# Mixture-of-experts decoder step on one core: the token gather with x as the stationary operand, an eighth 2 MB weight buffer in place of LN2's parameters, and two buffers by turns for w2

## The chip, the core and the metric

The kernel runs on one NeuronCore of a Trainium2 chip, as one launch. The metric is device time in microseconds, from the start of the program to its end. All matrices lie in the chip's HBM; the core has five engines that run their own instruction streams and meet at semaphores: PE (matmul), ACT, DVE, POOL (elementwise work of different kinds), and SP, which in this kernel does nothing but start DMA transfers.

## What is computed

One layer for 256 prompt tokens and 64 sample tokens (T = 320, D = 1024): a token mixer (the head), a LayerNorm, a mixture of experts, a second LayerNorm. Cut to what matters:

```
y  = layer_norm(ALPHA * x + token_mix(x), ln1_g, ln1_b)
y  = layer_norm(ALPHA * y + moe(y),       ln2_g, ln2_b)

def moe(x):                            # 32 experts, every token goes to 4 of them
    logits = x @ w_r + b_r
    top_v, top_e = top_k(logits, 4);  gate = softmax(top_v)
    for each expert e, for the tokens that chose it:
        h   = x_e @ w1[e] + b1[e]      # w1[e]: 1024 x 2048 float32, 8 MB
        g   = min(h[:, :1024], 7);  lin = clip(h[:, 1024:], -7, 7)
        act = g * sigmoid(1.702 * g) * (lin + 1)
        y  += gate_e * (act @ w2[e] + b2[e])   # w2[e]: 1024 x 1024 float32, 4 MB
```

The experts' weights are 32 x 12 MB, 403 MB in all, each read once.

## The kernel before, in words

**Head.** Up to about 350 us the token mixer runs with its weights in a ring of 1 MB slots. Then come the first LayerNorm, the router and the ranks of the tokens in their experts (lines 1655 to 1693). Every expert has 64 slots (CAP); further passes would follow if one had more tokens.

**The expert stage** runs pair by pair (`pair`, line 1744, on PE; 809 on ACT; 1259 on DVE): 16 pairs of an even (par = 0) and an odd expert (par = 1). Each expert passes PE as follows.

- *Up product* (line 1768): h = xg.T @ w1 in float32, eight chunks k of 128 input channels, four 512-wide products for each; a float32 product is two instructions in the trace. Two chunks use up one 2 MB weight buffer, so w1 takes four of them.
- *Gather for the next pair* (`gather_rows`, 1699): a 0/1 matrix `pick` (token x slot) is the stationary operand, the tokens' rows the moving one, 512 channels wide. The rows are split in two float32r parts, x_hi and x_lo, and there are three token tiles of 128, 128 and 64 rows, so a half of the channels is six products. The result lies slot by channel; ACT copies it to `xrow`, PE turns it to channel by slot with four transposes (`gather_turn`, 1707), and ACT writes it to `xg` with LayerNorm 1's scale and bias (`gathered`, 800). Half 0 is gathered after the even expert's up product, half 1 after the odd one's; half 0 is turned behind the second gather, half 1 at the end of the pair.
- *Activation*: DVE clips (`gm`, `lin`), ACT does Silu (`sg`), DVE multiplies (`act_s`), PE transposes it (1786), ACT copies it to `actT`.
- *Down product* (1813): eight 512-wide products for each of the two 2 MB halves of w2. The result is copied to `ypair` by ACT and DVE, and the pair's sum over experts (`combine_part`, 1734) is done between the chunks of the next pair's first up product.

**The weight buffers** lie in the memory of the ring: six of 2 MB (`big`), four for w1 and two for w2, and a seventh (`spare`) that holds the second half of w2 of the odd experts. SP issues the loads in a fixed order (lines 449 to 493): `others` loads w1 and the first half of w2 of expert e, each as soon as PE has finished with what the same buffer held for expert e - 1 (`slot_free`, `up_done`); `last` loads the second half of w2 of expert e + 1 once `y_done` shows that expert e - 1's output is finished. SP waits for one semaphore at a time, so a load stands behind all those before it. Seven loads (lines 464 to 475) are issued before PE starts the experts.

**LN2's parameters** (`ln2`, and `g2s`, `b2ln` for the sample tokens) are loaded by POOL's queue in the head (597) and kept to the end. The end (1338 to 1376) adds the last pair's parts, takes the second LayerNorm, and writes the outputs.

Of the kernel before, what the change touches and what calls it, by code (L numbers as in the profile page):

```python
# [24 lines left out]
P = 128  # L25
# [80 lines left out]
FREED = BIGS - 2  # L106
# [5 lines left out]
def build(nc, a, o):  # L112

    ctx = ExitStack()
    with ctx:
# [15 lines left out]
        def small(name, shape, dt=F32):  # L131
# [34 lines left out]
        x1T = at("x1T", [P, KD, T], rD)  # L166
        pick = at("pick", [P, 3, 2, CAP], rD, F32R)
        pickg = at("pickg", [P, 3, 2, CAP], rD + 1536)
        xrow = at("xrow", [P, D], rD + 3072)
# [11 lines left out]
        ln2 = at("ln2", [P, 2, D], rE + 12288)  # L181
        b2s = at("b2s", [3 * NE, D], rE + 20480, BF16)
# [4 lines left out]
        b1s = at("b1s", [3 * NE, 2 * D], rF, BF16)  # L187
        g2s = at("g2s", [P, HALF], rF + 8192)
        b2ln = at("b2ln", [P, HALF], rD + 7168)
        ypair = at("ypair", [P, D], rF + 4096)  # L190
# [5 lines left out]
        gm, sg, lin = (at(n, [P, 512], rG + 2048 * i) for i, n in enumerate(("gm", "sg", "lin")))  # L196
# [7 lines left out]
        hT_lo = at("hT_lo", [P, KD, T], rJ, F32R)  # L204
        xg = at("xg", [P, KD, 2, CAP], rJ)
        act_s = at("act_s", [P, 512], rJ + 4096)
        quads = at("quads", [P, T], rJ + 4096)
# [10 lines left out]
        spare = at("spare", [P, BIG], rH + 2048)  # L218
# [45 lines left out]
        late = small("late", [1, PASSES - 1])  # L264
# [6 lines left out]
        spare_full = sem("spare_full")  # L271
        slot_free = sem("slot_free")
# [21 lines left out]
        norm2_ready = sem("norm2_ready")  # L294
# [7 lines left out]
        x_halved, x_split, last_split, rows_done, rows_copied = (sem(n) for n in (  # L302
            "x_halved", "x_split", "last_split", "rows_done", "rows_copied"))
# [85 lines left out]
        PAIRS = NE // 2  # L389
        LAST_PARTS = (4, 0, 1, 2, 3)  # L390
# [3 lines left out]
        def norm_half(link, buf, tt, side, g, b):  # L394

            r, c = slice(0, ROWS[tt]), slice(HALF * side, HALF * side + HALF)
            v = buf[r, tt, c]
            link(nc.vector.scalar_tensor_tensor(out=v, in0=v, scalar=mv[r, tt, 0:1], in1=g[r, c],
                                                op0=ALU.subtract, op1=ALU.mult))
            return nc.vector.scalar_tensor_tensor(out=v, in0=v, scalar=rstd[r, tt:tt + 1], in1=b[r, c],  # L400
                                                  op0=ALU.mult, op1=ALU.add)

# [8 lines left out]
        def _(sp):  # L411
# [22 lines left out]
            def load(e, par, j):  # L434
# [8 lines left out]
                if par and j == BIGS - 1:  # L443
                    dst, full_sem = spare[:, :], spare_full
# [4 lines left out]
            def last(q, e, par):  # L449

                sp.wait_ge(y_done, q * NE + e - 1)
                load(bass.ds(e, 1), par, BIGS - 1)

            def others(q, e, par):

                before = q * NE + e - 1
                for j in range(BIGS - 1):
                    if j == W1_BIGS - 1:
                        sp.wait_ge(up_done, before + 1)
                    else:  # L460
                        sp.wait_ge(slot_free, before * FREED + (j if j < W1_BIGS else j - 1) + 1)
# [19 lines left out]
            others(0, NE - 3, 1)  # L481
            last(0, NE - 2, 0)
            others(0, NE - 2, 0)
            others(0, NE - 1, 1)
            last(0, NE - 1, 1)
            sp.wait_ge(npass_ready, 1)
            passes = sp.value_load(npass[0:1, 0:1], min_val=1, max_val=PASSES)
            with sp.If(passes > 1):
                with sp.Fori(1, passes) as q:
                    with sp.Fori(1, PAIRS + 1) as i:  # L490
                        for par in range(2):
                            others(q, 2 * i - 2 + par, par)
                            last(q, 2 * i - 2 + par, par)

            sp.wait_ge(y_left, 1)
# [13 lines left out]
        def _(pool):  # L509
# [87 lines left out]
            for i, w in enumerate(("ln1_g", "ln1_b", "ln2_g", "ln2_b")):  # L597
                pool.dma_start((ln1, ln2)[i // 2][:, i % 2, :], rows(a[w])).then_inc(ln_in, 16)
# [16 lines left out]
            for tt in (2, 0):  # L615
                r = slice(0, ROWS[tt])
                pool.wait_ge(x_halved, TILE_ORDER.index(tt) + 1)
                if tt == 0:
                    pool.wait_ge(x1_left, 3)
                pool.tensor_tensor(x_lo[r, tt, :], x[r, tt, :], x_hi[r, tt, :].bitcast(F32), ALU.subtract)\  # L620
                    .then_inc(x_split, 1)
# [8 lines left out]
        def _(act):  # L630
# [143 lines left out]
            def halve(tt):  # L774
# [4 lines left out]
                act.copy(x_hi[r, tt, :], x[r, tt, :]).then_inc(x_halved, 1)  # L779
# [15 lines left out]
            def rows_gathered(g, h):  # L795

                act.wait_ge(rows_done, 2 * g + h + 1)
                act.copy(xrow[:, HALF * h:HALF * h + HALF], ps[:, XG + h, :]).then_inc(rows_copied, 1)

            def gathered(g, h):  # L800

                act.wait_ge(xg_done, 2 * g + h + 1)
                for k in range(4 * h, 4 * h + 4):
                    ins = act.activation(xg[:, k, :, :].rearrange("p e c -> p (e c)"),  # L804
                                         ps[:, XG + h, P * (k % 4):P * (k % 4) + P], ACT.Identity,
                                         bias=gb1[:, 1, k:k + 1], scale=gb1[:, 0, k:k + 1])
                ins.then_inc(xg_ready, 1)

            def pair(q, i):
                for par in range(2):  # L810
                    e = (q * NE + 2 * i) + par
                    act.wait_ge(gm_ready, e + 1)
                    act.activation(sg[:, :], gm[:, :], ACT.Silu, scale=SW_ALPHA).then_inc(sg_ready, 1)  # L813
                    rows_gathered(q * (PAIRS + 1) + i + 1, par)
# [3 lines left out]
                    if par == 1:  # L818
                        gathered(q * (PAIRS + 1) + i + 1, 0)
                    act.wait_ge(y_done, e + 1)  # L820
                    act.copy(ypair[CAP * par:CAP * par + CAP, 0:512], ps[0:CAP, YB, :]).then_inc(y_left_out, 1)  # L821
                gathered(q * (PAIRS + 1) + i + 1, 1)

            for h in range(2):
                rows_gathered(0, h)
                gathered(0, h)
            act.wait_ge(lg_ready, 1)
            act.activation(ge[:, :, :], ge[:, :, :], ACT.Exp).then_inc(ge_ready, 1)
            act.wait_ge(ln_in, 64)
            for i, to in enumerate((g2s, b2ln)):  # L830
                for h in range(2):
                    r = slice(64 * h, 64 * h + 64)
                    act.copy(to[r, :], ln2[r, i, HALF * h:HALF * h + HALF]).then_inc(norm2_ready, 1)
# [5 lines left out]
            with act.If(passes > 1):  # L839
                with act.Fori(1, passes) as q:  # L840
                    for h in range(2):
                        rows_gathered(q * (PAIRS + 1), h)
# [13 lines left out]
        def _(dve):  # L856
# [301 lines left out]
            dve.wait_ge(ln_in, 64)  # L1158
# [51 lines left out]
            def last_lower(h):  # L1210

                c = slice(HALF * h, HALF * h + HALF)
                dve.tensor_tensor(x_lo[:, 1, c], x[:, 1, c], x_hi[:, 1, c].bitcast(F32), ALU.subtract)\
                   .then_inc(last_split, 1)

            dve.wait_ge(x_halved, 3)
# [22 lines left out]
            def choose(e, par):  # L1239

                dve.tensor_copy(sel[:, par, :], selcol[:, bass.ds(e, 1)].broadcast_to([3 * NE, CAP]))\
                   .then_inc(sel_ready, 1)

# [15 lines left out]
            def pair(q, i, first=False):  # L1259

                n = q * PAIRS + i
                dve.wait_ge(rows_done, 2 * (q * (PAIRS + 1) + i + 1))
# [21 lines left out]
                for par in range(2):  # L1284
# [8 lines left out]
                    dve.scalar_tensor_tensor(out=act_s[:, :], in0=lin[:, :], scalar=1.0, in1=sg[:, :],  # L1293
# [12 lines left out]
            for par in range(2):  # L1306
                choose(par, par)
# [3 lines left out]
            link(dve.tensor_scalar(late[:, :], thr[:, :], cmax[:, 0:1], None, ALU.is_lt))  # L1311
            link(dve.tensor_reduce(cmax[:, 1:2], late[:, :], AX.X, ALU.add))
            dve.tensor_scalar(npass[:, :], cmax[:, 1:2], 1.0, None, ALU.add).then_inc(npass_ready, 1)
            dve.wait_ge(npass_ready, 1)
# [11 lines left out]
            with dve.If(passes > 1):  # L1326
                with dve.Fori(1, passes) as q:
                    dve.wait_ge(rows_done, q * (2 * PAIRS + 2))
# [38 lines left out]
            dve.wait_ge(norm2_ready, 4)  # L1367
# [12 lines left out]
        def _(pe):  # L1380
# [313 lines left out]
            for key, n in TILES.items():  # L1694
                if n >= len(TILES) - 8:
                    pe.wait_ge(*copied(*key))
# [183 lines left out]
```

## Time and profile before

| | us |
|---|---|
| three runs | 1312.07 median (1308.16 to 1313.53) |
| profiled execution, first to last instruction (span) | 1313.0 |
| head, up to the first product of the gather | 361.0 |
| from there to the last down product's end | 931.7 |
| sums, LayerNorm 2 and outputs | 20.3 |
| busy: PE / DVE / ACT / POOL | 1250.1 / 395.9 / 275.5 / 212.8 |

The page gives no time of the profiled execution apart from its span, so the span is what sums stand against; it lies 0.9 us above the median of the runs.

PE's "busy" time includes its waiting in a pipeline of modelled ends, so 95% is not 95% of PE's peak. The granted clock (PEclk) is PE's clock as a share of 2.4 GHz: 1.0 is 2.4 GHz and 0.5 is 1.2 GHz.

### The profile page before, as it was taken

The numbers are of one execution on the slowest core, as the hardware profiler recorded it, in microseconds if no ns is written. First come the engines' busy times: TensorE is split into PE (matmuls) and PEld (weight loads), VectorE is DVE, ScalarE is ACT, GpSimd is POOL, SyncE is SP. The second block draws the span as 40 slices with busy tenths as digits, with TensorE's granted clock in tenths as the row PEclk, the third lists the DMA queues.
The fourth block names the chain that finished last, engine by engine and source line by source line (L and its number), as shares of the span: only waits on it lengthen the run. The fifth ranks groups of instructions, "written<-read, shape, count | busy, mean of one in ns | idle before, by whom it ended". The sixth has DMA issues, their size and how long they took to land.

```text
span 1313.0 us, 16020 instructions
## 1 busy us (share of the span) xinstructions
PE 1250.1 (95%) x6448; PEld 646.5 (49%) x6448; DVE 395.9 (30%) x748; ACT 275.5 (21%) x460; POOL 212.8 (16%) x98
## 2 busy tenths in 40 slices
PE   7999999999999999999999999999999999999995
PEld 7989889999833333333333333333333333333332
DVE  3553482365841121202112121212112121211215
ACT  3434443333331010111101011110101011110102
POOL 5665167765400000000000000000000000000000
PEclk9999999999979999999999999999999999999998
DMA  9554675745859999999999999999999999999992
GB/s 325 181 169 135 209 239 175 217 136 198 308 230 418 426 427 430 427 428 430 427 429 430 426 430 428 427 430 429 426 430 428 427 430 427 429 429 427 429 428 85
DMA packets 76955, 464.82 MB, mean 354 GB/s; under 512 B 5137, under 2 KB 43589, under 8 KB 52240
## 3 DMA queue, kind: packets, MB, share of 16 engines
q1 hardware_dynamic: 75328, 459.18, 85.8%
q0 software_dynamic: 1520, 5.12, 1.2%
q8 instruction: 26, 0.43, 0.1%
q14 instruction: 9, 0.07, 0.0%
q10 hardware_dynamic: 72, 0.03, 0.0%
HBM read 461.52 MB, written 2.90 MB: 354 GB/s over the span
## 4 chain that ended last, share of the span: by engine, by line
PE 71%; DMA 22%; DVE 3%; ACT 2%; POOL 1%; issue 1%; SPq 0%; DVEq 0%; ACTq 0%
PE ps L1768 24%; DMA big<-in_w 22%; PE ps L1409 17%; PE ps L1813 11%; PE ps L1727 5%; PE ps L1391 3%; PE ps L1420 2%; PE ps L1713 2%; PE ps L1496 1%; PE ps L1786 1%; PE ps L1515 1%; PE ps L1720 1%; POOL ring_lo L559 1%; PE ps L1793 1%; PE ps L1763 0%
## 5 line engine op out<-in xcount | busy, mean ns | idle before, releaser
L1768 PE MATMUL ps<-big,xg 128*64 128x512 f32 x2048 | 468.6, 599 | 27.1 <-DMA big<-in_w 27.0
L1768 PEld LDWEIGHTS ps<-big,xg 128*64 128x64 f32 x2048 | 138.3, 137 | 321.9 <-issue 254.2
L559 POOL TENSOR_TENSOR ring_lo<-ring,w_hi 128x2048 fp32r<-128x2048 f32 x39 | 185.7, 4769 | 110.4 <-ACT w_hi L642 110.3
L1813 PE MATMUL ps<-big,actT 128*64 128x512 f32 x768 | 171.6, 596 | 2.0
L611 POOL TENSOR_TENSOR yacc<-yacc,ln 128x512 f32<-128x512 f32 x1 | 1.6, 1646 | 947.1 <-ACT yacc L850 947.1
L813 ACT ACTIVATE sg<-gm 128x512 f32<-128x512 f32 x32 | 20.2, 631 | 540.1 <-DVE gm L1288 540.1
L1288 DVE TENSOR_SCALAR gm<-ps 128x512 f32<-128x512 f32 x32 | 22.1, 692 | 316.1 <-PE ps L1768 316.1
L1813 PEld LDWEIGHTS ps<-big,actT 128*64 128x64 f32 x768 | 53.1, 137 | 105.3 <-issue 92.3
L1257 DVE TENSOR_TENSOR yacc<-ps,yacc 128x512 f32<-128x512 f32 x75 | 51.9, 692 | 150.8 <-PE ps L1727 142.4
L1248 DVE COPY ypair<-ps 64x512 f32<-64x512 f32 x32 | 22.2, 694 | 237.1 <-PE ps L1813 237.1
L642 ACT CAST w_hi<-ring 128x2048 fp32r<-128x2048 f32 x39 | 74.0, 1899 | 49.1 <-PE ps L1409 33.4
L1727 PE MATMUL ps<-ypair,pickT 128*128 128x512 f32 x128 | 71.2, 642 | 0.0
L1409 PE MATMUL ps<-xT_hi,w_hi 128*128 128x320 f32 x384 | 65.7, 314 | 2.0 <-DVE w_hi L895 2.0
L1409 PE MATMUL ps<-xT_hi,ring_lo 128*128 128x320 f32 x384 | 64.7, 311 | 1.2 <-POOL ring_lo L559 1.2
L1409 PE MATMUL ps<-xT_lo,w_hi 128*128 128x320 f32 x384 | 65.1, 312 | 0.0
L821 ACT COPY ypair<-ps 64x512 f32<-64x512 f32 x32 | 18.5, 579 | 209.5 <-PE ps L1813 209.5
L1409 PEld LDWEIGHTS ps<-xT_hi,w_hi 128*128 128x128 f32 x384 | 59.1, 191 | 2.3 <-issue 2.1
L1409 PEld LDWEIGHTS ps<-xT_hi,ring_lo 128*128 128x128 f32 x384 | 58.7, 189 | 1.7 <-POOL ring_lo L559 1.7
L1409 PEld LDWEIGHTS ps<-xT_lo,w_hi 128*128 128x128 f32 x384 | 59.3, 191 | 0.0
L1813 PE MATMUL ps<-spare,actT 128*64 128x512 f32 x256 | 57.6, 592 | 0.0
L804 ACT ACTIVATE xg<-ps,gb 128x128 f32<-128x128 f32 x136 | 51.1, 459 | 6.5 <-PE ps L1713 5.2
L1391 PE MATMUL ps<-x_hi,pick 128*128 128x512 f32 (+1 forms) x102 | 48.4, 475 | 0.0
(300 smaller groups left out, 1113.1 us busy)
## 6 DMA issues: line engine op xcount, KB each, us to landing
big<-in_w SPq DMA_DIRECT2D x176, 2048.0 KB, 23.0
spare<-in_w SPq DMA_DIRECT2D x16, 2048.0 KB, 24.4
ring<-in_w_in SPq DMA_DIRECT2D x24, 1024.0 KB, 6.2
ring<-in_cache_mem_k SPq DMA_DIRECT2D x4, 1024.0 KB, 5.4
ring<-in_cache_mem_v SPq DMA_DIRECT2D x4, 1024.0 KB, 6.3
ring<-in_w_a_out SPq DMA_DIRECT2D x4, 1024.0 KB, 9.8
ring<-in_w_o SPq DMA_DIRECT2D x4, 1024.0 KB, 4.9
ring<-in_w_mk SPq DMA_DIRECT2D x2, 1024.0 KB, 5.4
```

Source lines behind the costliest of these rows:

```text
L559: pool.tensor_tensor(ring_lo[:, SLOTS[key] % HR, :], slot(*key), w_hi[:, SPLITS.index(key) % 2, :].bitcast(F32), ALU.subtract)\
L642: act.copy(w_hi[:, i % 2, :], slot(*key)).then_inc(w_high, 1)
L804: ins = act.activation(xg[:, k, :, :].rearrange("p e c -> p (e c)"), ps[:, XG + h, P * (k % 4):P * (k % 4) + P], ACT.Identity, bias=gb1[:, ...
L1248: dve.tensor_copy(ypair[row:row + CAP, HALF:D], ps[CAP:2 * CAP, YB, :]).then_inc(y_right_out, 1)
L1257: dve.tensor_tensor(total(t), ps[:, O0 + t % 2, :], total(t), ALU.add).then_inc(part_added, 1)
L1391: ins = pe.matmul(out, lhsT, rhs, start=(k == 0), stop=(k == last))
L1409: ins = pe.matmul(out, w[:, k, cols], rhs[x_part][:, k, :], start=(step + k == 0), stop=(step == 2 and k == nk - 1))
L1420: return pe.matmul(out, src[:, k, tokens], w[:, k, :], **flags)
L1713: ins = pe.transpose(ps[:, XG + h, P * k:P * k + P], every_other, ident[:, :])
L1727: return pe.matmul(out, pickT[:, P * tt:P * tt + P], ypair[:, HALF * dh:HALF * dh + HALF], start=True, stop=True)
L1768: ins = pe.matmul(ps[CAP * hh:CAP * hh + CAP, b, :], xg[:, k, par, :], big[:, w1_big, SLOT * kk + 512 * p:SLOT * kk + 512 * p + 512], star ...
L1813: ins = pe.matmul(ps[CAP * dh:CAP * dh + CAP, YB, :], actT[:, kk, j, :], w[:, kk, 512 * dh:512 * dh + 512], start=False, stop=(j == 1 and ...
```

## The change

1. **Gather.** x is stationary and `pick` moves: each of the eight channel chunks is a group of six products with a stationary 128 x 128 piece of x_hi or x_lo (64 rows in the third tile) and 128 moving columns (two experts by 64 slots). The result already lies channel by slot, so `xrow`, its copies on ACT and the transposes are gone. `x_hi` and `x_lo` are written in chunk order, so their writers on ACT, POOL and DVE read with a stride of two elements. Half 0 still follows the even expert's up product and half 1 the odd one's; ACT writes both halves to `xg` during the odd expert's down product.
2. **The first gather** goes chunk by chunk into four banks, with the first bias product ahead of it instead of two products whose result nobody uses (`keep_clock`); DVE and ACT write the first four chunks by turns; the second half is gathered after chunk 1 of the first up product.
3. **Buffers.** `spare_b` is an eighth buffer. w2 of the even experts goes to two `big` buffers, of the odd ones to `spare_b` and `spare_a`, both halves with one expert's lead. Eight loads come before PE starts.
4. **LN2's parameters** are loaded by SP after the last up product (six transfers), into a weight buffer that is free by then.
5. Moves without a cost of their own: `b1s`, `quads`, `x1T`, `ypair` lie elsewhere; Silu writes in place.

```diff
-            def gather_rows(g, h):
-                pe.wait_ge(pick_ready, g + 1)
-                contract(ps[:, XG + h, :],
-                         [(pick[0:ROWS[tt], tt, :, :].rearrange("p e s -> p (e s)"),
-                           part[0:ROWS[tt], tt, HALF * h:HALF * h + HALF])
-                          for tt in range(3) for part in (x_hi, x_lo)]).then_inc(rows_done, 1)
-            def gather_turn(g, h):
...
+            def gather_chunk(k, out):
+                return contract(out, [(part[0:ROWS[tt], tt, P * k:P * k + P],
+                                       pick[0:ROWS[tt], tt, :, :].rearrange("p e s -> p (e s)"))
+                                      for tt in range(3) for part in (x_hi, x_lo)])
+            def gather_half(h):
+                for k in range(4 * h, 4 * h + 4):
+                    ins = gather_chunk(k, ps[:, XG + h, P * (k % 4):P * (k % 4) + P])
+                return ins
+            def gather(g, h):
+                pe.wait_ge(pick_ready, g + 1)
+                gather_half(h).then_inc(xg_done, 1)
...
-                    gather_rows(g + 1, par)
+                        if par == 0 and first and k == 1:
+                            pe.wait_ge(last_split, 2)
+                            gather_half(1).then_inc(xg_done, 1)
+                    gather(g + 1, par)
-                    if par == 1:
-                        gather_turn(g + 1, 0)
...
-                gather_turn(g + 1, 1)
-            keep_clock(ps[:, XG, :], 2)
+            up_bias(0, 0)
...
+            pe.wait_ge(pick_ready, 1)
+            for k, b in enumerate(FIRST_BANKS):
+                gather_chunk(k, ps[:, b, 0:P]).then_inc(xg_done, 1)
```

The loads on SP (the first eight, and the rule for the rest):

```diff
-            def last(q, e, par):
-                sp.wait_ge(y_done, q * NE + e - 1)
-                load(bass.ds(e, 1), par, BIGS - 1)
-            def others(q, e, par):
-                before = q * NE + e - 1
-                for j in range(BIGS - 1):
...
+            def up_weights(q, e, par):
+                before = q * NE + e - 1
+                for j in range(W1_BIGS):
+                    if j == W1_BIGS - 1:
+                        sp.wait_ge(up_done, before + 1)
+                    else:
+                        sp.wait_ge(slot_free, before * (W1_BIGS - 1) + j + 1)
+                    load(bass.ds(e, 1), par, j)
+            def down_weights(q, e, par):
+                before = q * NE + e - 1
+                for j in range(W1_BIGS, BIGS):
+                    sp.wait_ge(half_done if j == W1_BIGS else y_done, before)
+                    load(bass.ds(e, 1), par, j)
             sp.wait_ge(*full(*last_use("wm", 1)))
             for j in range(2):
                 load(slice(0, 1), 0, j)
+            load(slice(1, 2), 1, W1_BIGS)
...
             with sp.Fori(0, PAIRS - 2) as i:
                 for par in (1, 0):
-                    e = 2 * i + 2 - par
-                    others(0, e, par)
-                    last(0, (i + 1) * 2 + (1 - par), 1 - par)
+                    up_weights(0, 2 * i + 2 - par, par)
+                    down_weights(0, 2 * i + 3 - par, 1 - par)
...
+            up_weights(0, NE - 3, 1)
+            down_weights(0, NE - 2, 0)
+            for e in (NE - 2, NE - 1):
+                up_weights(0, e, e % 2)
+            down_weights(0, NE - 1, 1)
...
+            sp.wait_ge(up_done, passes * NE)
+            for i, w in enumerate(("ln2_g", "ln2_b")):
...
+                sp.dma_start(ln2[:, i, :], rows(a[w])).then_inc(ln2_in, 16)
```

Where the order of the instructions moves: PE at the end of a pair, from the last gather product of the odd expert on. Before:

```order
L1391 MATMUL ps<-x_lo,pick 128x512
L1713 MATMUL ps<-ident,xrow 128x128 x4
L1786 MATMUL ps<-ident,act_s 128x128 x4
L1793 MATMUL ps<-ident,pickg 128x128 x2
L1793 MATMUL ps<-ident,pickg 128x64
L1720 MATMUL ps<-b1s,sel 64x512 x4
L1813 MATMUL ps<-big,actT 64x512 x8
L1813 MATMUL ps<-spare,actT 64x512 x8
L1713 MATMUL ps<-ident,xrow 128x128 x4
```

And with the change, from the same place:

```order
L1406 MATMUL ps<-pick,x_lo 128x128
L1797 MATMUL ps<-ident,act_s 128x128 x4
L1804 MATMUL ps<-ident,pickg 128x128 x2
L1804 MATMUL ps<-ident,pickg 128x64
L1732 MATMUL ps<-b1s,sel 64x512 x4
L1822 MATMUL ps<-spare_b,actT 64x512 x8
L1822 MATMUL ps<-spare_a,actT 64x512 x8
```

Both groups of transposes of `xrow` (ahead of those of `act_s`, and behind the down product) are gone; the first row stands for the last of 6 gather products before and of 24 after; both halves of the odd expert's w2 now come from spare buffers.

SP's queue of transfers at the change from the head to the experts, before (`in_w` is w1 or w2, each row 2 MB a piece):

```order
L420 DMA ring<-in_w_o 128x8x256 x4
L445 DMA big<-in_w 128x4096 x3
L445 DMA spare<-in_w 128x4096
L445 DMA big<-in_w 128x4096 x3
L476 UNCONDITIONAL_BRANCH
```

With the change:

```order
L429 DMA ring<-in_w_o 128x8x256 x4
L454 DMA big<-in_w 128x4096 x2
L454 DMA spare_b<-in_w 128x4096
L454 DMA big<-in_w 128x4096
L454 DMA spare_a<-in_w 128x4096
L454 DMA big<-in_w 128x4096 x3
L488 UNCONDITIONAL_BRANCH
```

Ahead of the loop stand eight loads where there were seven: the first half of expert 1's w2 has come in, third in the queue.

## Rows read from the trace of the kernel before

**Rows 1.** The page: span.

```profile
span 1313.0 us, 16020 instructions
```

**Rows 2.** Stretch: us, busy us (instructions) by engine, PEclk, DMA share, GB/s.

```profile
1100.00:1200.00 100.00, 96.01 (x418) 33.26 (x420) 21.36 (x46) 13.91 (x30) 0.00 (x0) 1.00 1.01 429
```

**Rows 3.** Chain that ended last, late in the experts and after: start us, us, what.

```profile
1139.30 24.46 DMA big<-in_w
...
1197.92 24.58 DMA big<-in_w
...
1222.54 3.65 PE ps L1768 x16
...
1281.83 1.79 PE ps L1391 x6
...
1285.80 6.90 PE ps L1813 x32
...
1293.43 0.89 issue
...
1301.32 0.67 DVE yacc L1368
```

**Rows 4.** The same chain in pair 1, where no load is waited for.

```profile
423.57 0.68 PE ps L1713 x4
...
443.15 1.80 PE ps L1391 x6
...
468.36 1.79 PE ps L1391 x6
...
479.21 0.68 PE ps L1713 x4
```

**Rows 5.** PE in order of time, the gather's 64-row products: start us, us, instructions.

```profile
444.22 0.50 PE L1391 MATMUL ps<-x_hi,pick 64*128 64x512 f32 x1
444.56 0.39 PE L1391 MATMUL ps<-x_lo,pick 64*128 64x512 f32 x1
```

**Rows 6.** PE in the head, stationary 128 columns changing at each product.

```profile
347.80 1.12 PE L1420 MATMUL ps<-w_hi,hT_lo 128*128 128x256 f32 x8
348.76 1.12 PE L1420 MATMUL ps<-ring_lo,hT_hi 128*128 128x256 f32 x8
```

**Rows 7.** PE in the head, 128 moving columns: transposes, and float32 products.

```profile
150.61 3.71 PE L1550 MATMUL ps<-ident,ring 128*128 128x128 f32 x32
92.72 0.71 PE L1504 MATMUL ps<-wsT,vn 128*128 128x128 f32 x4
93.36 0.43 PE L1505 MATMUL ps<-bd,vn 64*128 64x64 f32 x2
93.72 0.71 PE L1504 MATMUL ps<-wsT,vn 128*128 128x128 f32 x4
```

**Rows 8.** Stretches at the start of the experts, as rows 2.

```profile
362.00:364.00 2.00, 2.00 (x8) 0.69 (x6) 0.28 (x2) 0.38 (x1) 0.00 (x0) 0.50 0.02 8
372.00:374.00 2.00, 2.00 (x12) 1.04 (x12) 0.00 (x0) 1.20 (x4) 0.00 (x0) 1.00 0.00 0
```

**Rows 9.** PE in order of time, the first expert.

```profile
360.99 0.47 PE L1391 MATMUL ps<-x_hi,pick 128*128 128x512 f32 x1
365.29 0.77 PE L1391 MATMUL ps<-x_hi,pick 128*128 128x512 f32 x1
368.43 3.66 PE L1768 MATMUL ps<-big,xg 128*64 128x512 f32 x8
378.11 7.04 PE L1768 MATMUL ps<-big,xg 128*64 128x512 f32 x32
389.14 1.13 PE L1786 MATMUL ps<-ident,act_s 128*128 128x128 f32 x4 [2.20 <-DVE act_s L1293]
```

**Rows 10.** SP in order of time: the first loads that wait for a buffer.

```profile
374.83 3.78 SPq L445 DMA_DIRECT2D big<-in_w  x2
```

**Rows 11.** DMA issues: KB each, median us from issue to landing.

```profile
ln<-in_ln_b POOLq DMA_DIRECT2D x2, 512.0 KB, 8.2
```

More of the change, by code:

```diff
@@ L105 @@
 W1_BIGS = 4
-FREED = BIGS - 2
 FIRST_BIG = (NH - 4) % HR // 2
@@ L217, in build @@
         mtmp = at("mtmp", [P, 2, T], rK)
-        spare = at("spare", [P, BIG], rH + 2048)
+        spare_a = at("spare_a", [P, BIG], rH + 2048)
+        late = r0 + EXPERT_BIGS[0] * BIG * 4
+        ln2 = at("ln2", [P, 2, D], late)
+        g2s = at("g2s", [P, HALF], late + 8192)
+        b2ln = at("b2ln", [P, HALF], late + 10240)
         ident = small("ident", [P, P])
@@ L263, in build @@
         cmax = small("cmax", [1, 2])
-        late = small("late", [1, PASSES - 1])
+        over = small("over", [1, PASSES - 1])
         npass = small("npass", [1, 1], I32)
@@ L270, in build @@
         big_full = [sem(f"big_full{i}") for i in range(BIGS)]
-        spare_full = sem("spare_full")
-        slot_free = sem("slot_free")
+        spare_full = [sem(f"spare_full{i}") for i in range(2)]
+        slot_free, half_done = sem("slot_free"), sem("half_done")
         bank_full = [sem(f"bank_full{i}") for i in range(8)]
@@ L491, in _ @@
                         for par in range(2):
-                            others(q, 2 * i - 2 + par, par)
-                            last(q, 2 * i - 2 + par, par)
+                            up_weights(q, 2 * i - 2 + par, par)
+                            down_weights(q, 2 * i - 2 + par, par)
+            sp.wait_ge(up_done, passes * NE)
+            for i, w in enumerate(("ln2_g", "ln2_b")):
+                for h in range(2):
+                    half = a[w][HALF * h:HALF * h + HALF]
+                    sp.dma_start((g2s, b2ln)[i][64 * h:64 * h + 64, :],
+                                 half.unsqueeze(0).broadcast_to([64, HALF])).then_inc(ln2_in, 16)
+            for i, w in enumerate(("ln2_g", "ln2_b")):
+                sp.dma_start(ln2[:, i, :], rows(a[w])).then_inc(ln2_in, 16)
             sp.wait_ge(y_left, 1)
@@ L792, in _, with spread @@
             halve(1)
[L795 to L798 removed]
+            def spread(k, chunk):
+                return act.activation(xg[:, k, :, :].rearrange("p e c -> p (e c)"), chunk, ACT.Identity,
+                                      bias=gb1[:, 1, k:k + 1], scale=gb1[:, 0, k:k + 1])
             def gathered(g, h):
[L802 removed]
+                act.wait_ge(xg_done, 2 * g + h + 4)
                 for k in range(4 * h, 4 * h + 4):
[L804 to L806 removed]
+                    ins = spread(k, ps[:, XG + h, P * (k % 4):P * (k % 4) + P])
                 ins.then_inc(xg_ready, 1)
@@ L1835, in _ @@
                 with pe.Fori(1, passes) as q:
-                    pe.wait_ge(xg_ready, q * (2 * PAIRS + 2))
+                    pe.wait_ge(xg_ready, q * (2 * PAIRS + 2) + 1)
                     for h in range(2):
-                        gather_rows(q * (PAIRS + 1), h)
-                    for h in range(2):
-                        gather_turn(q * (PAIRS + 1), h)
+                        gather(q * (PAIRS + 1), h)
                     with pe.Fori(0, PAIRS) as i:
```

148 lines of the change are left out of this document (65 added, 83 removed).

## The prediction

> **What bounds the kernel now.** I read the stretches first, then the chain of waits from its end backwards, then PE in order of time at the start of the experts. The span is 1313.0 us [rows 1]; the median of the runs is 0.9 below it, and I sum against the span and take 0.9 off at the end. In the stretches of the expert stage the DMA engines are busy all the time (share 1.01, 429 GB/s) at a granted PE clock of 1.00 [rows 2]. In the chain PE waits once per pair for a load: one lands at 1139.30 + 24.46 = 1163.76, the next such at 1197.92 + 24.58 = 1222.50 [rows 3]. A pair is 12 loads of 2 MB, so a load takes 58.74 / 12 = 4.895 us. PE alone would need 479.21 - 423.57 = 55.64 us for a pair [rows 4]. So the loads set the pace, by 3.1 us per pair.
>
> But not at the end. The last load that PE waits for lands at 1222.50; what follows it is PE's own work up to 1285.80 + 6.90 = 1292.70, 70.2 us [rows 3]. That load is the last quarter of w1 of expert 29 (70.2 us are one pair and 14.5 us of the pair before). The rest of the span, 20.3 us, is sums and LayerNorm 2.
>
> Two sums therefore compete for the end of the last down product. **By the loads:** 1222.50, moved by what the stream of loads gains, and then PE's 70.2 us with their changes. **By PE:** its start in pair 1, 423.57 + 0.68 = 424.25 [rows 4], and 15 pairs of its own. Before, the second gives 424.25 + 15 x 55.64 = 1258.9, 34 us short of the first. The change lengthens it.
>
> **The eighth buffer: 0.** Count the loads up to expert 29's last quarter of w1. Before: 7 ahead of the stage, 28 rounds of 6, and 4, which is the 179th; 172 of them are issued as buffers come free. After: 8 ahead, 28 rounds of 6, and 4, the 180th; again 172. The new buffer brings the first half of expert 1's w2 in early, and that half now stands ahead of w1 in every round, so the load that PE waits for has as many before it as it had. Only the very last loads come 4.9 us earlier, and PE has its own work in front of them. If the count were wrong, the gain would be one load, 4.9 us; I keep 0 to -4.9.
>
> **The gather in the steady state.** It removes, per pair, two halves of six products (1.80 and 1.79 us) and two groups of transposes (0.68 each) [rows 4]: 4.95 us. It adds 48 products of 128 moving columns with a new stationary operand for each. No row of before shows such a float32r product, so I build it from the nearest.
> - A pass of 512 columns at 2.4 GHz is 0.213 us. Six of them are 1.28, and the half takes 1.80: 0.52 us are weight loads that aren't hidden. The two 64-row products start 0.34 apart [rows 5], 0.127 more than the pass; four such make the 0.52: into the half, into the 64-row tile, inside it, and out of it.
> - Where the load is hidden, the spacing of products with 128 new stationary columns is 0.96 / 8 = 0.12 us, at 256 columns [rows 6]. I take 0.12 at 128 columns too: the load is then the longer part.
> - So a chunk is 3 x 0.12 + 3 x (0.053 + 0.127) = 0.90, a half h = 4 x 0.90 + 0.13 = 3.7 us, against 1.8.
> - Bounds: transposes with 128 new columns run at 3.71 / 32 = 0.116 apart, so h = 2.8; float32 products of the same widths and the same change between 128 and 64 rows take 1.00 us for six (92.72 to 93.72) [rows 7], so h = 4.0. Beyond the rows, were every load unhidden, h = 24 x 0.18 + 0.13 = 4.45. My value lies between the first two ends and nearer to the second, whose alternation of 128 and 64 rows the gather shares.
>
> A pair of PE's own work is then 55.64 - 4.95 + 2 x 3.7 = 58.1 us, almost the loads' 58.74. The gather also fills PE's wait for the activation behind each up product; 1.8 us of it and what follows filled that already, since the chain goes through PE there without a gap, so the longer gather gains nothing back. ACT loses the two `xrow` copies and DVE nothing; neither is on the path.
>
> **The start of the experts.** PE's clock was granted 0.50 from 362 to about 372 us, then 1.00 [rows 8]. Before, the gather began at 360.99, the first up product at 368.43; its end was 378.11 + 7.04 = 385.15, and PE then stood idle 2.20 us until 389.14, because DVE, held up by the softmax, was late with the activation [rows 9]. After, the first bias product fills the place ahead of the gather. A half at half clock took 368.43 - 365.29 = 3.14; less 6 x 384 columns at 1.2 GHz (0.32 each) that is 1.22 per chunk. With the clock as before: one chunk at full clock (to 361.9), three at 1.22 (365.6), up-product chunk 0 at 3.66 for eight instructions (369.2), chunk 1 with the clock coming back (372.5), the second half of the gather 3.7 (376.2), the other six chunks 48 x 0.215 + 0.3 (386.8), a gather of 3.7, and the activation's transposes at 390.5, 1.4 later than before. With the clock at 1.00 throughout they come at 386.1, 3.0 earlier. The softmax's ACT work now comes ahead of the second half's copies, so DVE's late activation goes in both cases. The loads: the first that waits for a buffer was issued at 374.83 and the second at 374.83 + 3.78 - 0.33 = 378.3 [rows 10]; now at 372.5 and 379.6, or at 368.1 and 375.2 with the clock up. I take PE's start g = 0 (from 1.4 later to 3 earlier) and the stream's gain s = 1 (from 1.4 later to 4 earlier).
>
> **The end.** After 1222.50 PE has three halves and three groups of transposes: out go 1.79 + 0.68 + 0.68 + 1.80 + 1.79 + 0.68 = 7.42, in come 3 x 3.7 = 11.1: +3.7. Behind the last down product the transposes go too; there the chain has 0.89 us of PE's issue at 1293.43 [rows 3], of which I count 0.5 as gained (0 to 0.9). LN2's parameters: SP can issue six transfers once the last up product is done, at 1281.83; the same kind landed 8.2 us after its issue [rows 11], and DVE needs them at 1301.32 [rows 3]. With the queue of the last weights before them they are there by about 1292; 9 us to spare, price 0. SP has nothing behind them until the outputs.
>
> **The sum.** By the loads: 1292.7 - 1 + 3.7 = 1295.4. By PE: 424.25 + 15 x 58.1 = 1295.8. The later holds: +3.1, less 0.5 at the end, +2.6 on a span of 1313.0: 1315.6, or 1314.7 against the median. That is no change, since a difference under 0.5% (6.6 us) can't be told from none here.
>
> PE's sum weighs 30 h, the loads' 3 h. Under h = 3.7 the loads decide and the time hardly moves with h (h = 2.8: 1292.7, span 1312.5). Over it each tenth of a microsecond in h costs 3 us.
>
> A place where the skill gives another price: the Trainium skill, "TensorE: Matmul & The Clock Gate", section "Back-to-back issue gap", puts a sustained stream of weight load and 128-column product at about 81 ns each. That would be an estimate of h = 1.9 and a pair of 54.6 us, so the loads would decide, 1292.7 - 1 + 5.8 - 7.4 - 0.5, a time of some 1309. No row of before has float32r products this narrow; the nearest that has loads as wide stand 0.116 and 0.12 apart, so I give it one chance in ten, inside "no change".
>
> **Rivals.**
> 1. *PE becomes the bound: slower.* Place: the gather behind both up products of every pair. Mechanism: more of the 48 weight loads stand bare, because a pass of 0.053 us can't cover a load of 0.127. It decides from h = 3.85, where PE's sum is 4.5 above mine. At h = 4.0 [rows 7] a pair is 58.7 and the end 1304.6, a span of 1324.4, 1323.5 against the median; at h = 4.45 a pair is 59.6 and the time 1337. For it: the gather's own rows show bare loads at the 64-row tile, and four chunks meet that tile where a half met it once. Against it: the head's stationary operands change with each product without a gap. Chance 0.31.
> 2. *The eighth load counts in full, and the narrow gather is cheap: faster.* If the 172 don't hold and the loads gain 4.9, with s = 4 and h = 2.8: 1292.7 - 4.9 - 4 + 1.0 - 0.5 = 1284.3, a span of 1304.6, 1303.7 against the median. PE's sum allows it (424.25 + 15 x 56.3 = 1268.6). For it: the DMA engines stand idle between 362 and 374 [rows 8], time for two loads more. Against it: the count, and that it needs a low h too. Chance 0.19.
> 3. *No change by any route,* mine and the skill's 1309: 0.50, with a range of its own from 1307 to 1319.
>
> Range: from the faster rival to between the slower one's two times, 1304 to 1332. Faster by over 0.5%: 0.19; within: 0.50; slower: 0.31.
>
> **What would show it.** The groups by line: 24 gather products per half in 3.7 us (2.8 or 4.0 would show the ends). The chain: if the loads still decide, a load per pair stands in it, with the last one for expert 29; if PE does, it runs through PE alone from pair 1 on and the DMA share of the stretches falls under 1. The first wait: SP's first load of the loop before 374.8. The end: from the last up product to the end no wait for LN2's parameters. I am wrong if h lies outside 2.8 to 4.0, or if the load waited for last moves by more than 4 us.

## The result, and the profile after

The changed kernel takes 1351.05 us (median of four runs, 1339.46 to 1356.02) against 1310.15 before (the three runs above and one more): a ratio of 1.0287, 95% interval 1.0256 to 1.0318. It is slower, and outside the predicted range. The profiled run took 1346.79 us. The medians here and below leave out executions in a slower state, of which three turned up (2150.42 us at a granted clock of 0.551 in the padded version below, 4460.29 in the sorted one and 5507.85 in the kernel before, both at 1.00), and what put them there is open.

The page of the changed kernel: PE's busy time and share, the granted clock in 40 slices, the DMA engines in the same slices, the chain's shares by engine, and the loads' time from issue to landing. The last row is the same time in the kernel before.

```profile
span 1344.7 us, 16860 instructions
PE 1310.2 (97%) x6920; PEld 720.8 (54%) x6920; DVE 396.4 (29%) x750; ACT 251.2 (19%) x420; POOL 211.8 (16%) x96
PEclk9999999999898999999999999999889999999888
DMA  9553676546689999999999999999989999999862
PE 94%; DVE 2%; ACT 2%; POOL 1%; issue 1%; DMA 0%; ACTq 0%; DVEq 0%
big<-in_w SPq DMA_DIRECT2D x160, 2048.0 KB, 12.7
...
big<-in_w SPq DMA_DIRECT2D x176, 2048.0 KB, 23.0
```

The chain holds no load any more (0%): PE is the bound from the first pair to the last, and a load lands 12.7 us after its issue, where it took 23.0 before. The clock's row falls under nine tenths of full speed in slices 11 and 13 (the first gather and the first experts), in 29 and 30 and from 38 on; in slice 30 the DMA row falls with it, to 8: where PE is slow, the DMA engines have time to spare.

The chain of the changed kernel, start us, us, what: first where the clock is up, then late in the run. L1406 is the gather, L1797 and L1804 the transposes of the activation and of `pickg`, L1732 the bias, L1822 the down product.

```profile
507.84 3.83 PE ps L1406 x24
...
535.16 3.83 PE ps L1406 x24
538.99 0.68 PE ps L1797 x4
539.66 0.42 PE ps L1804 x3
540.09 0.55 PE ps L1732 x4
540.64 6.87 PE ps L1822 x32
...
566.25 3.83 PE ps L1406 x24
...
1247.17 4.27 PE ps L1406 x24
1251.44 1.06 PE ps L1797 x4
1252.50 0.72 PE ps L1804 x3
1253.22 0.99 PE ps L1732 x4
1254.22 8.37 PE ps L1822 x32
```

The same five steps take 12.35 us in the upper place and 15.41 in the lower. The granted clock of short stretches says why (the column before the last two is PEclk):

```profile
1246.00:1250.00 4.00, 4.00 (x25) 2.62 (x21) 2.08 (x4) 0.63 (x1) 0.00 (x0) 1.00 0.97 414
1250.00:1254.00 4.00, 4.00 (x18) 2.89 (x19) 0.49 (x1) 1.47 (x4) 0.00 (x0) 0.54 1.04 442
1254.00:1256.00 2.00, 2.00 (x8) 0.71 (x6) 0.00 (x0) 1.93 (x6) 0.00 (x0) 0.50 0.98 418
1256.00:1258.00 2.00, 2.00 (x8) 0.52 (x6) 0.00 (x0) 0.00 (x0) 0.00 (x0) 0.72 0.96 410
1258.00:1262.00 4.00, 4.00 (x22) 1.26 (x20) 0.00 (x0) 0.00 (x0) 0.00 (x0) 1.00 0.79 336
...
656.00:658.00 2.00, 2.00 (x13) 1.12 (x14) 0.49 (x1) 1.47 (x4) 0.00 (x0) 0.59 1.00 426
...
500.00:600.00 100.00, 99.58 (x484) 41.64 (x482) 18.35 (x37) 10.73 (x24) 0.00 (x0) 1.00 1.01 428
900.00:1000.00 100.00, 100.00 (x432) 38.34 (x429) 19.97 (x43) 8.42 (x18) 0.00 (x0) 0.91 0.96 406
```

Near the end of this gather the clock is granted at half (1.2 GHz), and it comes back to 2.4 GHz in the wide products of the down product. PE is busy for the whole of each short stretch, as far as its modelled ends show; there was no idle time before the fall. The same happens at the end of 12 of the 32 gathers in the pairs, or within 1 us behind it: three times from 390 to 455, once at 656, four times from 922 to 1018 and four times from 1222 to 1319. In 11 of the 12 it catches the four transposes of the activation, which take 1.06 us in place of 0.68; the fall at 656 comes just behind them.

Inside a gather, PE in order of time (start us, us, engine, line):

```profile
1247.37 0.27 PE L1406 MATMUL ps<-pick,x_hi 128*128 128x128 f32 x1
1247.49 0.27 PE L1406 MATMUL ps<-pick,x_lo 128*128 128x128 f32 x1
1247.69 0.32 PE L1406 MATMUL ps<-pick,x_hi 64*128 64x128 f32 x1
1247.86 0.27 PE L1406 MATMUL ps<-pick,x_lo 64*128 64x128 f32 x1
1248.06 0.33 PE L1406 MATMUL ps<-pick,x_hi 128*128 128x128 f32 x1
1248.22 0.28 PE L1406 MATMUL ps<-pick,x_lo 128*128 128x128 f32 x1
```

Between 128-row products it is 0.11 to 0.12 us from start to start; from 128 rows to 64 it is 0.20, then 0.17, and back again 0.20, 0.16.

And the chain's marks of the start and the end of the sum: the first gather, the first up product of pair 1, the last down product.

```profile
360.27 6.68 PE ps L1406 x24
...
429.27 3.43 PE ps L1780 x16
...
1317.92 7.27 PE ps L1822 x32
```

So the 31.7 us between the two spans split without a rest. Pair 1 starts at 429.27, not 424.25 [rows 4]: +5.0. Fifteen pairs last until 1317.92 + 7.27 = 1325.19, that is 895.9 against 868.45: +27.5. From there to the end it is 19.5, not 20.3: -0.8. A pair at full clock takes 566.25 - 507.84 = 58.41 us; fifteen of them are 876.2, so 19.7 us of the 895.9 are the clock, about 2 us for each of the ten falls from pair 1 on.

### The profile page after: what moved, and what is told of

It is laid out like the page before. It is cut to its first block, busy times and chain, and to the rows that moved or that the text cites. A ratio compares the mean times of both kernels' runs of the same rounds, so it can differ in the third digit from the quotient of the medians.

```text
span 1344.7 us, 16860 instructions
## 1 busy us (share of the span) xinstructions
PE 1310.2 (97%) x6920; PEld 720.8 (54%) x6920; DVE 396.4 (29%) x750; ACT 251.2 (19%) x420; POOL 211.8 (16%) x96
## 4 chain that ended last, share of the span: by engine, by line
PE 94%; DVE 2%; ACT 2%; POOL 1%; issue 1%; DMA 0%; ACTq 0%; DVEq 0%
PE ps L1780 33%; PE ps L1822 17%; PE ps L1424 17%; PE ps L1406 10%; PE ps L1739 5%; PE ps L1797 2%; PE ps L1435 2%; PE ps L1742 1%; PE ps L1732 1%; PE ps L1511 1%; PE ps L1530 1%; POOL ring_lo L578 1%; PE ps L1775 1%; PE ps L1804 1%; ACT actT L833 0%
## 5 line engine op out<-in xcount | busy, mean ns | idle before, releaser
L1780 PE MATMUL ps<-big,xg 128*64 128x512 f32 x2048 | 461.9, 596 | 0.0
L1780 PEld LDWEIGHTS ps<-big,xg 128*64 128x64 f32 x2048 | 144.0, 137 | 289.4 <-issue 286.9
L1406 PE MATMUL ps<-pick,x_hi 128*128 128x128 f32 (+1 forms) x408 | 121.9, 315 | 0.8 <-DVE pick L1253 0.8
L1822 PE MATMUL ps<-big,actT 128*64 128x512 f32 x512 | 116.4, 608 | 2.3 <-ACT actT L833 2.3
L831 ACT ACTIVATE gm<-gm 128x512 f32<-128x512 f32 x32 | 20.2, 632 | 517.6 <-DVE gm L1301 517.6
L1406 PE MATMUL ps<-pick,x_lo 128*128 128x128 f32 (+1 forms) x408 | 108.0, 281 | 0.0
L1406 PEld LDWEIGHTS ps<-pick,x_hi 128*128 128x128 f32 (+1 forms) x408 | 78.2, 192 | 45.3 <-issue 28.0
L1406 PEld LDWEIGHTS ps<-pick,x_lo 128*128 128x128 f32 (+1 forms) x408 | 80.0, 196 | 0.0
L1822 PEld LDWEIGHTS ps<-big,actT 128*64 128x64 f32 x512 | 37.1, 141 | 76.2 <-issue 75.6
L1822 PE MATMUL ps<-spare_b,actT 128*64 128x512 f32 x256 | 64.6, 651 | 0.0
## 6 DMA issues: line engine op xcount, KB each, us to landing
big<-in_w SPq DMA_DIRECT2D x160, 2048.0 KB, 12.7
```

The lines of the kernel that those rows point to most:

```text
L1406: ins = pe.matmul(out, lhsT, rhs, start=(k == 0), stop=(k == last))
L1780: ins = pe.matmul(ps[CAP * hh:CAP * hh + CAP, b, :], xg[:, k, par, :], big[:, w1_big, SLOT * kk + 512 * p:SLOT * kk + 512 * p + 512], star ...
L1822: ins = pe.matmul(ps[CAP * dh:CAP * dh + CAP, YB, :], actT[:, kk, j, :], w[:, kk, 512 * dh:512 * dh + 512], start=False, stop=(j == 1 and ...
```

## The experiments

Theory 1: the new gather alone does it, by making PE the bound and by letting the clock fall. Rival: the buffers, the order of the loads or LN2's late load crowd the transfers. In each ratio the other side is the kernel before on the same chip; "clock" is the mean granted clock of the profiled execution (0.969 for the changed kernel).

**Old gather, the rest of the change kept** (old_gather). The other half of the change by itself:

```diff
+        xrow0 = at("xrow0", [P, HALF], rD + 7168)
+        xrow1 = at("xrow1", [P, HALF], rF + 7680)
...
-                    gather(g + 1, par)
+                    gather_rows(g + 1, par)
...
+                    if par == 1:
+                        gather_turn(g + 1, 0)
...
+                gather_turn(g + 1, 1)
```

> The changed kernel with the old gather put back (pick stationary, rows of x moving, then transposes); the eighth buffer, the order of the loads and LN2's late load stay as in the changed kernel. Theory 1 (the new gather alone made the kernel slower: it makes TensorE the bound, 58.35 us a pair at full clock against 55.64, and in some 12 of 32 gathers the granted clock falls to 0.5 behind it): PE waits for one load a pair again, mean granted clock 0.985 to 0.995, time 1305 to 1316 us. Rival (the eighth buffer, the order of the loads or LN2's late load slow it, by crowding the transfers): 1335 to 1352 us, and a clock that falls now and then.

Measured: 1312.58 us, ratio 1.0007 (0.9991 to 1.0023), clock 0.991. A load per pair stands in the chain again, the last at 1196.03 + 24.57 = 1220.60. The eighth buffer, the order and LN2's late load together make no difference that these runs can tell, as predicted.

**New gather alone** (new_gather), its first gather included, in the kernel before with its seven buffers:

```diff
-                    gather_rows(g + 1, par)
+                    gather(g + 1, par)
...
-                    if par == 1:
-                        gather_turn(g + 1, 0)
```

> The kernel before with only the gather changed; seven buffers, the old order of the loads, LN2's parameters loaded early. Theory 1 (the gather alone): 1335 to 1355 us, mean granted clock 0.960 to 0.978, no load waited for behind pair 1. Rival (buffers and loads): 1305 to 1316 us, clock 0.985 to 0.995.

Measured: 1351.09 us, ratio 1.0301 (1.0269 to 1.0334), clock 0.965. That is the whole of the loss; the rival falls. Its trace has 12 falls of the clock behind gathers too, at other times: one at 654, four from 712, four from 956, three from 1200.

**128 rows throughout** (pad64). The third tile filled up with zeros:

```diff
+            for rest in (pick[64:P, 2, :, :], x_hi[64:P, 2, :], x_lo[64:P, 2, :]):
+                link(pool.memset(rest.bitcast(F32), 0.0))
-                return contract(out, [(part[0:ROWS[tt], tt, P * k:P * k + P],
-                                       pick[0:ROWS[tt], tt, :, :].rearrange("p e s -> p (e s)"))
+                return contract(out, [(part[:, tt, P * k:P * k + P],
+                                       pick[:, tt, :, :].rearrange("p e s -> p (e s)"))
```

> The changed kernel with the third token tile's x and pick filled up to 128 rows with zeros, so that all 24 products of a gather half have 128-row weights. Rows of the changed kernel: 0.11 us between 128-row products, 0.16 to 0.20 at a 64-row one. So a half takes 24 x 0.11 = 2.7 us and not 3.83, and a pair at full clock 58.35 - 2.2 = 56.2, below the loads' 58.74. Theory 1a (the clock falls because the stretch is long and made of products that wait for their weights): it falls less often, loads are waited for again, 1308 to 1320 us, clock over 0.98. Theory 1b (any stretch of 128-column products lets the clock fall): it falls about as often, clock 0.965 to 0.978, 1320 to 1338 us. Rival (the 64-row products cost nothing): 1340 to 1352 us.

Measured: 1310.85 us (nine runs), ratio 1.0001 (0.9985 to 1.0016), clock 0.990. The gather and pair 1 in its chain:

```profile
409.81 2.83 PE ps L1408 x24
...
421.04 3.43 PE ps L1782 x16
```

A half takes 2.83 us; pair 1 starts 3.2 us before that of the kernel before, the clock stands at 1.00 in every stretch of 20 us from 380 to 1300, and the loads are the bound again (DMA 21% of the chain). Theory 1a holds as far as this goes, but two things changed at once: the length of the stretch and the 64-row products.

**The gather cut in two** (split). Two chunks go in between the steps of the up product:

```diff
+                        if k in (5, 6):
+                            gather(g + 1, par, (k - 5,))
-                    gather(g + 1, par)
+                    gather(g + 1, par, (2, 3)).then_inc(xg_done, 1)
```

> The changed kernel with each gather half cut in two: two chunks (12 products) behind the sixth and seventh step of the up product, between 512-column products, and two chunks behind it as now. The same products, in shorter stretches of 128 columns (1.9 us and not 3.8). Theory 1a (a long stretch lets the clock fall): clock over 0.985, a pair 58.4 to 58.8 us, 1325 to 1335 us. Theory 1b (the number of 128-column products counts, wherever they stand): clock 0.960 to 0.978, 1343 to 1355 us. Both have TensorE as the bound, with no load waited for.

Measured: 1342.8 us, ratio 1.0245 (1.0218 to 1.0272), clock 0.988. The clock did as theory 1a said, with three falls left in the trace (at 419, 480 and 1135), and the time did not; the size was a miss. In order of time on PE, the first chunk of two pairs and the transposes of the second expert between them:

```profile
503.68 0.33 PE L1406 MATMUL ps<-pick,x_hi 128*128 128x128 f32 x1
...
539.28 0.75 PE L1801 MATMUL ps<-ident,act_s 128*128 128x128 f32 x4 [0.34 <-DVE act_s L1306]
...
563.12 0.33 PE L1406 MATMUL ps<-pick,x_hi 128*128 128x128 f32 x1
```

And in its chain, a step of the up product behind a chunk:

```profile
504.70 1.87 PE ps L1782 x8
```

A pair takes 59.44 us with the clock up, 1.0 more than 58.41. 0.34 of it is the wait for the activation that the half gather no longer fills. About 0.6 is the up product itself: each of the four steps a pair that now follow a chunk takes 1.87 us, where an unbroken up product has 6.87 / 4 = 1.72. So the clock was won back and the gain spent on PE's own time, which is the bound here.

**The length alone** (pad64_long). The 128-row gather, with ten more products ahead:

```diff
+                for t in range(10):
+                    c = P * (t % 4)
+                    pe.matmul(ps[:, XG + h, c:c + P], (x_hi, x_lo)[t % 2][:, t % 2, c:c + P],
+                              pick[:, t % 2, :, :].rearrange("p e s -> p (e s)"), start=True, stop=True)
```

> The run with 128-row products throughout (pad64), with ten more such products at the head of each gather half, whose sums are overwritten: 34 x 0.11 = 3.8 us, as long as the changed kernel's 3.83, but with no 64-row product. Theory 1a (a stretch of 128-column products that is this long lets the clock fall): mean granted clock 0.960 to 0.978, 1340 to 1352 us. Theory 1c (the 64-row products in it let the clock fall, the length alone does not): clock 0.985 to 0.995 and TensorE still the bound with 58.4 us a pair, 1323 to 1331 us; this would be the time of the changed kernel without falls.

Measured: 1322.46 us, 0.5 under the expected range, ratio 1.0085 (1.0070 to 1.0099), clock 0.992. Its chain (L1723 are the added products), and a stretch in which the changed kernel had 0.91:

```profile
526.61 1.26 PE ps L1723 x10
527.87 2.68 PE ps L1408 x24
...
585.13 1.26 PE ps L1723 x10
```

```profile
900.00:1000.00 100.00, 99.58 (x521) 43.78 (x522) 18.67 (x37) 9.54 (x20) 0.00 (x0) 1.00 1.01 428
```

3.94 us of narrow products and no fall, here or in any stretch of 20 us from 380 to 1300: theory 1a falls as I had put it, the length of the stretch alone isn't it. The run also gives the price of PE as the bound with the clock up: 58.52 us a pair, 1322.5.

**The same 24 products, sorted by rows** (sorted64).

```diff
-                for k in range(4 * h, 4 * h + 4):
-                    ins = gather_chunk(k, ps[:, XG + h, P * (k % 4):P * (k % 4) + P])
+                for tiles in ((0, 1), (2,)):
+                    for k in range(4 * h, 4 * h + 4):
+                        for tt in tiles:
+                            for part in (x_hi, x_lo):
+                                ins = pe.matmul(ps[:, XG + h, P * (k % 4):P * (k % 4) + P],
+                                                part[0:ROWS[tt], tt, P * k:P * k + P],
...
```

> The changed kernel with the same 24 products in another order: the sixteen 128-row ones of all four chunks first, then the eight 64-row ones together. Theory A (each 64-row product costs its weight load, wherever it stands): 16 x 0.11 + 8 x 0.17 = 3.1 us a half, a pair 57.0 us. Theory B (the change between 128 and 64 rows costs): 16 x 0.11 + 8 x 0.11 + 0.2 = 2.8 us, a pair 56.4 us. With the clock up (theory 1a, shorter stretch) loads are waited for again in both: 1308 to 1320 us. If the 64-row products let the clock fall (1c): clock 0.960 to 0.980, 1320 to 1340 us.

Measured: 1315.28 us (nine runs), ratio 1.0024 (1.0013 to 1.0035), clock 0.989, at 1.00 in every stretch of 20 us from 380 to 1300. A half takes 2.96 us, between the two theories' sizes, and the rows decide for B:

```profile
527.56 0.27 PE L1723 MATMUL ps<-pick,x_lo 128*128 128x128 f32 x1
527.77 0.33 PE L1723 MATMUL ps<-pick,x_hi 64*128 64x128 f32 x1
527.93 0.27 PE L1723 MATMUL ps<-pick,x_lo 64*128 64x128 f32 x1
528.04 0.28 PE L1723 MATMUL ps<-pick,x_hi 64*128 64x128 f32 x1
528.16 0.27 PE L1723 MATMUL ps<-pick,x_lo 64*128 64x128 f32 x1
```

Behind the change of rows (0.21, then 0.16) the 64-row products stand 0.11 apart like the others. A change costs 0.145 to 0.15 us over two spacings of 0.11; the changed kernel's half has eight, and 2.68 (24 products without a change, in pad64_long) + 8 x 0.145 = 3.84 is close to the 3.83 that it takes.

**Sorted and lengthened** (sorted64_long), to tell half-filled rows from the changes; the edit is against sorted64:

```diff
+                for t in range(8):
+                    c = P * (t // 2)
+                    pe.matmul(ps[:, XG + h, c:c + P], (x_hi, x_lo)[t % 2][0:64, 2, c:c + P],
+                              pick[0:64, 2, :, :].rearrange("p e s -> p (e s)"), start=True, stop=True)
-                for tiles in ((0, 1), (2,)):
+                for tiles in ((2,), (0, 1)):
...
```

> Each gather half with its 64-row products in one run and its 128-row ones in another (sorted64, 2.96 us), lengthened by eight more 64-row products whose sums are overwritten: 32 products, 32 x 0.11 + 0.2 = 3.8 us, as long as the changed kernel's 3.83, half of the products with 64 rows, but one change of rows in place of eight. Theory 1d (the changes of rows, with the 0.16 to 0.20 us from product to product that they bring, let the clock fall): clock 0.985 to 0.995 and 1320 to 1328 us with TensorE as the bound, as with ten more 128-row products (1322.5). Theory 1c (products that fill half of the rows let the clock fall): clock 0.960 to 0.978, 1338 to 1352 us.

Measured: 1325.83 us, ratio 1.0116 (1.0092 to 1.0140), clock 0.986. A half takes 1.03 + 2.83 = 3.86 us, with half of its products on 64 rows. From 900 to 1000 us the clock is at 1.00, but it falls behind 2 of the 32 halves:

```profile
800.00:802.00 2.00, 2.00 (x8) 0.73 (x4) 0.69 (x1) 0.00 (x0) 0.00 (x0) 0.50 1.00 426
...
1152.00:1154.00 2.00, 2.00 (x10) 0.91 (x8) 0.69 (x1) 0.37 (x1) 0.00 (x0) 0.50 1.00 426
```

So 12 of 32 with eight changes inside the half, 2 of 32 with one, none without (pad64_long). Theory 1c falls as the main cause, and the changes of rows (1d) decide most of it. But since the equally long stretch of 128-row products had no fall at all, half-filled rows, or the one change that is left, aren't cleared as a smaller cause.

**The order of the loads.** A version for the end of the stream, on the old gather (order_old) and on the 128-row one (order_pad), both with the eighth buffer:

```diff
+        AHEAD = 4
...
-            with sp.Fori(0, PAIRS - 2) as i:
+            with sp.Fori(0, AHEAD) as i:
                 for par in (1, 0):
                     up_weights(0, 2 * i + 2 - par, par)
                     down_weights(0, 2 * i + 3 - par, 1 - par)
...
+            up_weights(0, 2 * AHEAD + 1, 1)
+            with sp.Fori(AHEAD + 1, PAIRS) as i:
+                for par in range(2):
+                    up_weights(0, 2 * i + par, par)
+                    down_weights(0, 2 * i + par, par)
```

> Old gather and eighth buffer (as old_gather, 1312.6), but from expert 10 on w2 of an expert is loaded behind its own w1 and not ahead of it. Theory (the loads set the pace, 4.895 us each, and what counts is how many stand ahead of the last that PE waits for with 70.2 us of its own work behind it): the third expert from the end gets its w1 two loads sooner, and the last load (w2 of expert 31, 184 loads behind the start of the stream) bounds the end: 378.7 + 184 x 4.895 + about 3 = 1282.4 for the last down product against 1290.9, 1302 to 1306 us. Rival (the loads at the end are hidden anyway, or the queue runs dry for want of free buffers): 1309 to 1320 us.

Measured: 1306.33 us, 0.3 over the expected range, ratio 0.9956 (0.9943 to 0.9968). Its chain: the last w1 that PE waits for, and the last half of the last down product behind the last load:

```profile
1186.05 24.47 DMA big<-in_w
...
1280.86 3.68 PE ps L1820 x16
```

That w1 lands at 1210.52, 10.1 us before old_gather's 1220.60; two loads are 9.8. The down product ends at 1284.54; 1282.4 was expected, 1290.9 is old_gather's.

> The same order of the loads with the new gather filled up to 128 rows (pad64, 1311.6). Theory: PE needs 56.2 us a pair, still under the loads' 58.74, so the stream of loads sets the end: 1302 to 1307 us. Rival (PE's own 56.2 us a pair against 55.64 end last, or the clock falls): 1307 to 1316 us.

Measured: 1303.96 us, ratio 0.9937 (0.9925 to 0.9949), the same place at 1277.63 + 3.68 = 1281.31. This version is 0.6% below the kernel before, and so below the changed one too.

With AHEAD = 14 (order_late), so that only the last two experts' w2 change places:

> As order_old (old gather, 1306.3), with the change of the order of the loads put off to expert 30: only w2 of expert 30 and 31 change places with their w1. Theory (the end is set by the 172 loads ahead of w1's last quarter of expert 29, whose place this leaves as it was, and PE's 70.2 us behind it): no gain over old_gather, 1310 to 1315 us. Rival (what helped in order_old was the load that ends last, w2 of expert 31 behind w1 of expert 31): 1304 to 1308 us.

Measured: 1310.82 us, ratio 0.9991 (0.9978 to 1.0004). No gain: what counts is the number of loads ahead of the w1 that PE waits for with its own work behind it, and putting the last load last does nothing by itself.

## Why the prediction was wrong, step by step

- *The loads set the pace before:* right. With the old gather the rest of the change can go in and the time stays (old_gather).
- *The eighth buffer, 0:* right, and by the count: the same 172 loads, the same time (1.0007). order_old takes two loads away from that count and gains, order_late takes none away and doesn't.
- *The gather, h = 3.7:* 3.83, inside the bounds. That the working came so near is partly luck: I let each of the two 64-row products load bare, and sorted64 shows that only the change between 128 and 64 rows costs. As a size this is 58.41 - 58.1 = 0.3 us a pair, 4.7 in the 15 pairs. PE's sum was the later one already at h = 3.7, by 0.4 us; h = 3.85, from which rival 1 made the kernel slower, was nearly reached.
- *By PE: 424.25 + 15 x 58.1 = 1295.8:* this is the step that failed. Measured is 1325.2, and PE did decide. Of the 29.4 us, 4.7 are h, 5.0 the start and 19.7 the clock. The term took PE's rows at full clock for the whole stage, because the stretches of before show 1.00 [rows 2]; I had looked at the clock only where it was already low, at the start. But the change puts twice in each pair a piece of work that the trace of before has nowhere in the steady state. Without falls the time would be near pad64_long's 1322.5 (an estimate from a pair about as long, 58.52 against 58.41), inside the range and close to what rival 1 gave for h = 4.0 (1323.5).
- *The start, g = 0:* wrong, 5.0 later and outside my bounds. The first gather's 24 products took 6.68 us, where I had 4.6, since the clock was at half for all of them; and it was at half again behind the two gathers of pair 0, at 390 and 418 (L1797 at 1.06). pad64, with 2.83 us a half, starts pair 1 at 421.04.
- *The end:* right. No wait for LN2's parameters; the tail is 0.8 shorter, 0.5 was said.
- *Rival 1* had the place, the sign and PE as the bound; it had 0.31. Its reason, weight loads that stand bare, isn't what sorted64 shows, and its price stopped at PE's own time at full clock.

The Trainium skill, "TensorE: Matmul & The Clock Gate", section "Back-to-back issue gap", gives about 81 ns for such a pair of load and product; the 128-row products here stand 0.11 us apart, so the h of 1.9 estimated from it is not what these float32r products take (2.83 in pad64). The Trainium skill, same page, section "HAM oscillation — how this bites in real kernels", tells of clocks that fall while PE waits for transfers; in this trace PE waited for nothing when the clock fell (4.00 busy of 4.00 us), so this fall is of another kind than that section's.

What stays open: why the falls come in clusters (three groups of 3 or 4 gathers and one alone, out of 32 that are all alike) and not behind each gather; and whether it is the change of rows itself or the slower succession it brings, since sorting removed both. The number of changes isn't enough by itself either: split keeps all eight a half, in stretches of 0.96 and 1.92 us, and has 3 falls. That the runs of the changed kernel differ by 16 us goes with their clock (0.975 at 1339.46, 0.961 and 0.962 at 1355 and 1356), but what makes one run fall more often was not tried.

## What to carry to other kernels

When a change puts a new kind of work on an engine that has little slack, ask two things beside its length: does the slack cover it in every round (here 58.41 against 58.74 us, no margin), and does the clock that you read beside the old work hold beside the new. Keep products with equal numbers of rows together or fill them up with zeros: it gave 0.9 and 1.0 us per 24 products here, and the clock. Filling up left the time of the kernel before (1.0001); the sorted version stayed 0.2% over it (1.0024), which was not traced. In a stage bound by its loads, count the loads ahead of the last one that has much work behind it; moving two of them behind it gave 0.5%, where the eighth buffer by itself gave nothing; without that buffer the order was not tried.

## What the runs showed of the hardware that was not expected

- A change between 128-row and 64-row stationary operands costs about 0.15 us (sorted64, and the rows inside a gather above); 64-row products among themselves run at the same 0.11 us as 128-row ones.
- The granted clock can fall to 0.5 with PE busy without a break, as far as the modelled ends show: behind 24 products of 128 columns with eight changes of rows in 3.83 us it fell in 12 places of 32; behind 32 with one change in 3.86 us in 2 of 32; behind 34 without a change in 3.94 us in none.
- No fall outlasted the down product behind its gather: the clock was back at 1.00 before that ended (1256 to 1258 us in the example).
